# Sparse attention: both matrix products as three f32r passes over split operands, and the value product two key blocks behind the transposes

## The edit

Queries, keys, values and the transposed probabilities are each split into a high part (a ScalarE copy, rounded to f32r) and a low part (a VectorE subtraction). Both products become three f32r passes, hi*hi, hi*lo, lo*hi, instead of one fp32 matmul; the transposes stay fp32. The value product runs two key blocks behind its transpose instead of one, with three buffers of split probabilities. VectorE loses the small scaling of the maximum: the reduction now works on the logits with factor -SCALE and a minimum.

```diff
+    LAG, PT = 2, 3
...
-        prT = sb("prT", [P, 2, GH, P])
-        mx, nm, sm, rs = (sb(n, [P, NT * N_HEADS]) for n in ("mx", "nm", "sm", "rs"))
+        pT_hi, pT_lo = (sb(n, [P, PT, GH * P], F32R) for n in ("pT_hi", "pT_lo"))
+        q_hi, q_lo = (sb(n, [P, 2, N_HEADS, P], F32R) for n in ("q_hi", "q_lo"))
+        k_hi, k_lo = (sb(n, [P, N_KV, S], F32R) for n in ("k_hi", "k_lo"))
+        v_hi, v_lo = (sb(n, [P, NT, N_KV * HEAD_DIM], F32R) for n in ("v_hi", "v_lo"))
+        nm, sm, rs = (sb(n, [P, NT * N_HEADS]) for n in ("nm", "sm", "rs"))
...
+        def part_of(n, part):
+            b, g = groups[n]
+            base = sum(x + 1 for x, _ in groups[:n])
+            return base, range(part * (b + 1 + LAG) // GH, (part + 1) * (b + 1 + LAG) // GH)
...
                 def logits(n):
                     b, hd = heads[n]
                     if n >= 2:
-                        pe.wait_ge(max_ready, n - 1)
+                        pe.wait_ge(nm_ready, n - 1)
+                    if hd == 0:
+                        pe.wait_ge(q_lo_set, b + 1)
+                    if n in (0, GH):
+                        pe.wait_ge(k_lo_set, n // GH + 1)
                     for c in range(0, LENS[b], BANK):
                         m = min(BANK, LENS[b] - c)
-                        last = nc.tensor.matmul(pq[:, n % 2, c:c + m], qT[:, hd, b * P:(b + 1) * P], kT[:, hd // GH, c:c + m], start=True, stop=True)
+                        last = three_passes(nc, pq[:, n % 2, c:c + m], [x[:, b % 2, hd] for x in (q_hi, q_lo)], [x[:, hd // GH, c:c + m] for x in (k_hi, k_lo)], True, True)
                     last.then_inc(q_sum, 1)
...
-                    for i in range(part * (b + 2) // GH, (part + 1) * (b + 2) // GH):
+                    for i in steps:
                         m = base + i
                         if i <= b:
                             if m >= 2:
-                                pe.wait_ge(pT_ready, m - 1)
+                                pe.wait_ge(pT_lo_set, m - 1)
                             for r in range(GH):
                                 last = nc.tensor.transpose(pt[:, m % 2, r * P:(r + 1) * P], pr[:, n % 2, r, i * P:(i + 1) * P], core.ident[:])
                             last.then_inc(p_turned, 1)
-                        if i:
-                            pe.wait_ge(pT_ready, m)
-                            last = nc.tensor.matmul(po[:, n % 2], v[:, i - 1, g * HEAD_DIM:(g + 1) * HEAD_DIM], prT[:, (m - 1) % 2].rearrange("p r n -> p (r n)"), start=i == 1, stop=i == b + 1)
-                            if i == b + 1:
+                        if i >= LAG:
+                            key = i - LAG
+                            pe.wait_ge(pT_lo_set, base + key + 1)
+                            if n == 0:
+                                pe.wait_ge(v_lo_set, 1)
+                            if g == 0 and key == NT // 2:
+                                pe.wait_ge(v_lo_set, 2)
+                            last = three_passes(nc, po[:, n % 2], [x[:, key, g * HEAD_DIM:(g + 1) * HEAD_DIM] for x in (v_hi, v_lo)], [x[:, (base + key) % PT] for x in (pT_hi, pT_lo)], key == 0, key == b)
+                            if key == b:
                                 last.then_inc(pv_sum, 1)
...
+                def split_q(b):
+                    if b >= 2:
+                        act.wait_ge(q_sum, N_HEADS * (b - 1))
+                    nc.scalar.copy(q_hi[:, b % 2], qT[:, :, b * P:(b + 1) * P]).then_inc(q_hi_set, 1)
                 def keep_part(n, part):
                     b, g = groups[n]
-                    base = sum(x + 1 for x, _ in groups[:n])
-                    for i in range(part * (b + 2) // GH, (part + 1) * (b + 2) // GH):
+                    base, steps = part_of(n, part)
+                    for i in steps:
                         if i <= b:
-                            keep_turned(base + i)
+                            m = base + i
+                            act.wait_ge(p_turned, m + 1)
+                            nc.scalar.copy(pT_hi[:, m % PT], pt[:, m % 2]).then_inc(pT_hi_set, 1)
+                split_q(0)
+                nc.scalar.copy(k_hi[:, 0], kT[:, 0]).then_inc(k_hi_set, 1)
+                nc.scalar.copy(k_hi[:, 1], kT[:, 1]).then_inc(k_hi_set, 1)
+                nc.scalar.copy(halves(v_hi, 0), halves(v, 0)).then_inc(v_hi_set, 1)
                 for n in range(len(groups) + 1):
                     for r in range(GH):
                         if n:
@@ -2146,21 +2171,44 @@
                             hn = GH * n + r
                             act.wait_ge(nm_ready, hn + 1)
                             if n >= 2 and r == 0:
                                 act.wait_ge(pv_sum, n - 1)
-                            nc.scalar.activation(pr[:, n % 2, r, 0:LENS[b]], lg[:, hn % 2, 0:LENS[b]], ACT.Exp, bias=nm[:, hn:hn + 1], scale=SCALE, accum_out=sm[:, hn:hn + 1]).then_inc(exp_ready, 1)
+                            nc.scalar.activation(pr[:, n % 2, r, 0:LENS[b]], lg[:, hn % 2, 0:LENS[b]], ACT.Exp, bias=nm[:, hn:hn + 1], scale=-1.0, accum_out=sm[:, hn:hn + 1]).then_inc(exp_ready, 1)
+                            if g == 0 and r == 0 and b + 1 < NT:
+                                split_q(b + 1)
+                            if n == 2 and r == 1:
+                                nc.scalar.copy(halves(v_hi, 1), halves(v, 1)).then_inc(v_hi_set, 1)
             @block.vector
             def _(dve):
                 vec = nc.vector
-                dve.wait_ge(consts, 32)
-                dve.wait_ge(cleared, 1)
+                def split_q(b):
+                    dve.wait_ge(q_hi_set, b + 1)
+                    vec.tensor_tensor(q_lo[:, b % 2], qT[:, :, b * P:(b + 1) * P], q_hi[:, b % 2].bitcast(F32), ALU.subtract).then_inc(q_lo_set, 1)
+                def split_k(g):
+                    dve.wait_ge(k_hi_set, g + 1)
+                    vec.tensor_tensor(k_lo[:, g], kT[:, g], k_hi[:, g].bitcast(F32), ALU.subtract).then_inc(k_lo_set, 1)
+                def split_v(c):
+                    dve.wait_ge(v_hi_set, c + 1)
+                    vec.tensor_tensor(halves(v_lo, c), halves(v, c), halves(v_hi, c).bitcast(F32), ALU.subtract).then_inc(v_lo_set, 1)
+                def split_part(n, part):
+                    b, g = groups[n]
+                    base, steps = part_of(n, part)
+                    for i in steps:
+                        if i <= b:
+                            m = base + i
+                            dve.wait_ge(pT_hi_set, m + 1)
+                            vec.tensor_tensor(pT_lo[:, m % PT], pt[:, m % 2], pT_hi[:, m % PT].bitcast(F32), ALU.subtract).then_inc(pT_lo_set, 1)
...
+                split_q(0)
+                split_k(0)
+                split_k(1)
+                dve.wait_ge(consts, 32)
+                dve.wait_ge(cleared, 1)
+                for n in range(len(groups) + 1):
                     for r in range(GH):
-                        hn = GH * n + r
-                        dve.wait_ge(q_sum, hn + 1)
-                        if hn >= 2:
-                            dve.wait_ge(exp_ready, hn - 1)
-                        vec.tensor_tensor_reduce(lg[:, hn % 2, 0:LENS[b]], pq[:, hn % 2, 0:LENS[b]], add, 1.0, -3.0e38, ALU.add, ALU.max, mx[:, hn:hn + 1]).then_inc(max_ready, 1)
-                        dve.wait_ge(max_ready, hn + 1)
-                        vec.tensor_scalar(nm[:, hn:hn + 1], mx[:, hn:hn + 1], -SCALE, None, ALU.mult).then_inc(nm_ready, 1)
-                        if r:
-                            finish(hn - 1)
-                    finish(GH * n + GH - 1)
+                        if n < len(groups):
+                            b, g = groups[n]
+                            add = causal[:, b, 0:LENS[b]] if b < PICK else bias[:, AT[b]:AT[b] + LENS[b]]
+                            hn = GH * n + r
+                            dve.wait_ge(q_sum, hn + 1)
+                            if hn >= 2:
+                                dve.wait_ge(exp_ready, hn - 1)
+                            vec.tensor_tensor_reduce(lg[:, hn % 2, 0:LENS[b]], pq[:, hn % 2, 0:LENS[b]], add, -SCALE, 3.0e38, ALU.add, ALU.min, nm[:, hn:hn + 1]).then_inc(nm_ready, 1)
+                        if n:
+                            split_part(n - 1, r)
+                        if n < len(groups):
+                            if r:
+                                finish(hn - 1)
+                            if n == 0 and r == 1:
+                                split_v(0)
+                            if g == 0 and r == 1 and b + 1 < NT:
+                                split_q(b + 1)
+                            if n == 2 and r == 2:
+                                split_v(1)
+                    if n < len(groups):
+                        finish(GH * n + GH - 1)
                     if n:
                         keep_out(n - 1)
-                keep_out(len(groups) - 1)
...
```

(43 more changed lines are left out.)

## The program it belongs to

```python
# one block of 128 queries; sel holds the chosen keys of each query
k_sel = jax.vmap(lambda kk, ii: kk[ii])(k, sel)
v_sel = jax.vmap(lambda vv, ii: vv[ii])(v, sel)
logits = jnp.einsum('btgrd,btkgd->btgrk', qg, k_sel).astype(jnp.float32) * scale
logits = jnp.where(valid[:, :, None, None, :], logits, -jnp.inf)
prob = jax.nn.softmax(logits, axis=-1).astype(v.dtype)
o = jnp.einsum('btgrk,btkgd->btgrd', prob, v_sel)
```

## Where the time went without the edit

| what | before |
|---|---|
| median of three runs | 2926.3 us (2925.27 to 2928.93) |
| profiled execution: its own time / its span | 2925.29 us / 2923.5 us |
| TensorE matmul busy, whole span | 2668.8 us (91%) |
| VectorE busy, whole span | 1888.3 us (65%) |
| ScalarE busy, whole span | 1530.9 us (52%) |
| mean granted TensorE clock | 0.954 |
| the attention stage, first to last instruction | 1859.95 to 2034.4 us |

### Its profile

How to read it: one execution, slowest core, us unless ns; L and a number is a source line. 1 busy time by engine, 2 the same in 40 slices (tenths; PEclk the granted TensorE clock), 3 DMA queues, 4 the chain that set the end, 5 groups by cost and what they waited for, 6 DMA issues and landing times. The chain is left out here.

```text
span 2923.5 us, 31462 instructions
## 1 busy us (share of the span) xinstructions
PE 2668.8 (91%) x11906; PEld 2070.4 (71%) x11906; DVE 1888.3 (65%) x2550; ACT 1530.9 (52%) x1707; POOL 178.3 (6%) x158
## 2 busy tenths in 40 slices
PE   6999989983999999988989998698957999999998
PEld 5888868773888888876855443354846888888877
DVE  4112233446899888976443888664267889889964
ACT  4122120122787788765333555455126887887864
POOL 0000000001111111100000000100001111111100
PEclk8999989996999999998999999799978999999999
DMA  3222253225999999985011000001047999999851
GB/s 145 104 80 105 77 194 101 73 67 214 356 383 386 386 384 379 373 325 204 27 42 58 1 29 1 10 1 51 7 169 278 385 378 377 383 388 387 336 222 51
DMA packets 129541, 578.62 MB, mean 198 GB/s; under 512 B 28912, under 2 KB 32880, under 8 KB 74736
## 3 DMA queue, kind: packets, MB, share of 16 engines
q1 hardware_dynamic: 110096, 543.02, 48.7%
q0 software_dynamic: 19296, 33.60, 3.1%
HBM read 549.28 MB, written 63.96 MB: 210 GB/s over the span
## 5 line engine op out<-in xcount | busy, mean ns | idle before, releaser
L1340 DVE TENSOR_TENSOR exp_w_lo<-experts_raw,exp_w_hi 128x2048 fp32r<-128x2048 f32 x400 | 909.3, 2289 | 147.2 <-ACT exp_w_hi L1337 144.9
L1337 ACT CAST exp_w_hi<-experts_raw 128x2048 fp32r<-128x2048 f32 x400 | 762.3, 1913 | 185.7 <-PE exp_ph L355 89.9
L353 PE MATMUL exp_ph<-exp_w_hi,exp_xT_hi 128*128 128x512 f32 x1200 | 477.3, 398 | 5.7 <-DVE exp_xT_lo L1328 5.5
L355 PE MATMUL exp_ph<-exp_w_hi,exp_xT_lo 128*128 128x512 f32 x1200 | 470.7, 392 | 0.0
L354 PE MATMUL exp_ph<-exp_w_lo,exp_xT_hi 128*128 128x512 f32 x1200 | 470.1, 392 | 0.0
L353 PE MATMUL exp_py<-exp_w_hi,exp_small 128*128 128x512 f32 x672 | 270.9, 403 | 16.5 <-DVE exp_small L1334 8.3
L355 PE MATMUL exp_py<-exp_w_hi,exp_small 128*128 128x512 f32 x672 | 265.4, 395 | 0.0
L353 PEld LDWEIGHTS exp_ph<-exp_w_hi,exp_xT_hi 128*128 128x128 f32 x1200 | 227.9, 190 | 52.7 <-DVE exp_xT_lo L1328 6.7
L354 PE MATMUL exp_py<-exp_w_lo,exp_small 128*128 128x512 f32 x672 | 265.0, 394 | 0.0
L355 PEld LDWEIGHTS exp_ph<-exp_w_hi,exp_xT_lo 128*128 128x128 f32 x1200 | 227.0, 189 | 48.7
L354 PEld LDWEIGHTS exp_ph<-exp_w_lo,exp_xT_hi 128*128 128x128 f32 x1200 | 227.3, 189 | 45.2
(11 more groups left out here) (334 smaller groups left out, 3909.3 us busy)
## 6 DMA issues: line engine op xcount, KB each, us to landing
experts_raw<-in_moe_w SPq DMA_DIRECT2D x400, 1024.0 KB, 7.8
gm_in_chunks<-in_a_w_in SPq DMA_DIRECT2D x8, 2048.0 KB, 8.6
gmlp_rows<-gin_act_out SPq DMA_DIRECT2D x64, 256.0 KB, 2.0
gout_v<-gmlp_rows SPq DMA_DIRECT2D x16, 512.0 KB, 5.0
gout_u<-gmlp_rows SPq DMA_DIRECT2D x16, 512.0 KB, 3.9
gout_raw<-in_a_w_out SPq DMA_DIRECT2D x16, 512.0 KB, 8.8
xn_rows<-ffn_xn SPq DMA_DIRECT2D x16, 512.0 KB, 2.6
experts_raw<-in_ple_w_gate SPq DMA_DIRECT2D x8, 1024.0 KB, 7.1
```

Source lines behind the costliest of these rows:

```text
L353: nc.tensor.matmul(out, x[0], w[0], start=first, stop=False)
L355: return nc.tensor.matmul(out, x[1], w[0], start=False, stop=last)
L1337: return nc.scalar.copy(w_hi[:, slot], raw[:, source])
L1340: return nc.vector.tensor_tensor(w_lo[:, slot], raw[:, source], w_hi[:, slot].bitcast(F32), ALU.subtract)
```

## Measured

Change in run time: +0.23%.

The kernel after took 2935.05 us (median of 9 runs, 2933.73 to 2937.13) against 2928.93 us before (median of 9 runs, 2925.27 to 2931.81). The ratio is 1.0023, with a 95% interval of 1.0014 to 1.0032: slower by about 6 us. The profiled execution of after took 2935.99 us, its span is 2934.1 us.

What follows compares the result with a forecast made beforehand. The prediction took TensorE to bound most of the attention stage before, and VectorE its middle after the change. First blocks +8, middle -6 and last products 0 gave +2 us, so 2928.5 us, range 2917 to 2940.

Steps and rivals of the forecast that it cites:

- The saving on TensorE: Attention-stage products: three f32r passes take 0.68 us against 0.86, saving 0.18 on each of 144 products, 26 us less.
- VectorE as the new bound of blocks 3 to 7: Middle stretch: VectorE's 111 us of work exceeds TensorE's 101; with waits the stretch takes 116, 6 less than before.
- The first blocks: First three blocks: VectorE rises from 26.9 to about 41 us; the stretch ends near 45 instead of 36, 8 more.
- The last products: Last group of the stage, products only: gains 1.4 us and loses about 1 to the added split.
- The granted clock: TensorE's clock in the attention stage: already 1.00 in the middle, said to matter little where VectorE bounds.
- +8 - 6 + 0: Forecast stage change: 8 us more in the first blocks, 6 less in the middle, 0 in the last products; +2 us.
- practically unchanged: Whole kernel: 2928.5 us, within 0.2% of the time before, given a chance of 0.42.
- The strongest way to a faster kernel: Deeper lag fills VectorE's idle time; stage falls from 174.5 us to 158 and about 10, total near 2920; faster: 0.25.

## Looking back

### Why the prediction was right in its range and low in the first blocks

**Main cause.** The change moves work from TensorE to VectorE in a stage where only the later blocks are bound by TensorE. TensorE's busy time in the stage fell by 10.8 us (164.3 to 153.5; where it bound, by 14.2), VectorE's rose by 46.5 (106.4 to 153.0). The first three blocks, where TensorE was busy for 29.7 of 36.3 us, grew by 12.9 us, and blocks 3 to 7 gave back only 5.0. VectorE's 72 subtractions of the probabilities made the difference: with them taken out, together with TensorE's waits for them, and the matmuls left, blocks 3 to 7 gave back 15.1 us, the stage shrank by 19.3 and the kernel ran at 0.9964 of the kernel before. Part of the loss is where this work stands: with the normalization moved ahead of the subtractions, and the work the same, the first three blocks and blocks 3 to 7 together were 3.2 us shorter, of the 8.2 that the stage had lost, and the whole kernel ran at 1.0009 of the kernel before, with 1 inside the interval. Part is TensorE's granted clock, which the forecast had at nothing; how much, no run separates in the first blocks.

**The saving on TensorE: right.** I took 0.18 us a product from the pitches (the distance from start to start) of one fp32 product and three f32r passes. From one set of transposes to the next it became 1.13 us instead of 1.30. The Trainium skill, "FP8 and Floating Point Precision", section "TensorE Precision Notes", has true FP32 as four passes through the array. The trace comes near it: 0.86 us for an fp32 product of 512 columns is 3.7 times the 0.23 of one f32r pass.

**VectorE as the new bound of blocks 3 to 7: right in the length, only half in the mechanism.** I forecast 111 us of VectorE work and 101 of TensorE work in a stretch of 116; it is 105.0 and 105.9 in 116.7. So neither engine bounds alone. With the same work, but the value product only one key block behind its transpose (and one buffer fewer), the stretch took 127.8 us: how the two engines wait for each other sets the length as much as the work does. VectorE's part was too high for two reasons. I counted each subtraction at 0.65 us, near its record of 0.69, but consecutive ones start 0.60 us apart. And I took only 3 us for the small scalings that went away, where the kernel before had 6.0 in these blocks:

```profile
L2180 DVE TENSOR_SCALAR att_nm<-att_mx 128x1 f32<-128x1 f32 x39 | 6.0, 154 | 1.4
```

TensorE's part was 5 too low; the likely reason, not tested, is that the record of a pass is longer than its pitch (0.39 against 0.23 us), so that every stop of TensorE adds a drawn-out end to its busy time. That the length still came out at 116 is in part luck.

**The first blocks: the step that failed.** I forecast that "with half of its old idle time it ends near 45 instead of 36: 8 more". They took 49.1 us, 12.9 more. The work was not underestimated (41 forecast, 37.7 measured); the waits were. I let VectorE fill half of its idle 9.4 us, while they grew to 11.4. VectorE runs in order, and the new subtraction stands between a head's reduction and the next normalization. There it waits for four transposes and a ScalarE copy behind them: 6.7 us of such waits in the first three blocks. Two things that I had at nothing lengthen them. Seven of the ten sets of transposes ran at half clock, and twice ScalarE first copied the queries of the next block (waits of 1.49 and 0.86 us), though I had said that its large copies would not bound. The start is 2.1 us later, as q and k have to be split first; that I had at 3. Moving the normalization ahead of the subtractions took 2.3 us off these blocks.

**The last products: right in number, by luck.** I took no change, a gain of 1.4 us less about 1 for the added split, and they grew by 0.3 us. In the kernel that had more TensorE work in the first three blocks only, the same instructions ran at full clock and took 15.1 us, 1.3 less than before the change. In the changed kernel a spell at half clock (mean 0.90) took 1.6 us of that back.

**The granted clock: the other step that failed.** I held that it "matters little where VectorE bounds". The clock of the first blocks fell from 0.85 to 0.68. With TensorE fed repeated logits and idle transposes it was back at 0.86, and these blocks took 50.9 us, which looks as if the clock cost nothing. But that kernel kept TensorE busy for 9 us more, in part with logits that stand ahead of the transposes. Its block 3, with the instructions of the changed kernel and no more, took 20.8 us at a clock of 0.84 against 18.7 at 1.00. So one spell at half clock cost 2.1 us there and 1.6 in the last products, although TensorE is not busy throughout in either.

**The sum.** +8 - 6 + 0 was forecast for the stage, +12.9 - 5.0 + 0.3 came. 2928.5 us was forecast and 2935.05 measured, inside the range of 2917 to 2940. Of the 6.5 us between them, 2.6 are due to the kernel before, which took 2928.93 us beside the changed one and not the 2926.3 that I started from. I called the likeliest outcome "practically unchanged", and it is slower by 0.23%, just outside that band. The strongest way to a faster kernel, VectorE's idle time filled completely, didn't come: it is idle for 29.6 of 182.6 us.

**What stays open.** Each product alone in three passes left the total where it was (0.9999 and 0.9998) and the stage about 3 us shorter; how much of that is the folded scaling wasn't measured. Why the two together cost the first blocks 12.9 us, where the halves cost 4.0 and 3.4, is shared between VectorE's work, its waits and the clock (0.68 with both, 0.82 with either) in parts that no run separates.

### What to carry to other kernels

Trading one fp32 product for three f32r passes saved about a fifth of the product's time on TensorE (0.68 us instead of 0.86), and the price was a subtraction on VectorE for every tile made inside the stage. Sum both engines for each stretch, and count the trade as a gain only where TensorE bounds and VectorE has that much idle time. Where two changes each fit into the slack of the same engine, the two together may not: either half alone was neutral here, and the two together were slower by 0.23%. On an engine that runs in order, put what is surely ready (the normalization of the head before) ahead of what waits for a chain of two other engines; here that was worth at most about 3 us. And test a suspicion on the clock without adding work to the chain in question: compare stretches with equal instructions at two clocks.

### What the runs showed of the hardware

**The order of ScalarE's table load changed.** Before, the stage began with the table load (ScalarE's loading of the table for the exponential), while ScalarE had nothing to do. With the copies of q, k and v at its head the load stands behind them, in the chain to the first exponential. The timeline of ScalarE in after:

```profile
1860.72 1.04 ACT L2150 CAST att_q_hi<-at_qT 128x1024 fp32r<-128x1024 f32 x1 [6.95 <-PEq L105]
...
1863.56 1.04 ACT L2164 CAST att_v_hi<-at_v 128x1024 fp32r<-128x1024 f32 x1
...
1864.62 1.28 ACT L2175 ACT_TABLE_LOAD   x1
...
1865.91 0.40 ACT L2175 ACTIVATE att_pr<-att_lg,att_nm 128x128 f32<-128x128 f32 x1
```

The first reduction had its minimum at 1865.65, so the load cost about 0.25 us here. The Trainium skill, "ScalarE: Activation LUTs", section "What ACT_TABLE_LOAD costs", states about 1283 ns for the load; the 1.28 us of this row agree. The same section adds a drain of about 1380 ns to a switch of table; no such time stands beside the load here, where the copy ends at 1864.60 us and the exponential starts 0.01 us behind the load.

**The granted clock fell inside the stage, after gaps of TensorE, but not each time.** In the last products TensorE stood 0.80 and then 0.96 us, and ran at half clock (1.2 GHz) for some microseconds: the passes of one product start 0.43 us apart, then 0.23 again.

```profile
2032.24 1.12 PE L2125 MATMUL att_pt<-ident,att_pr 128*128 128x128 f32 x4 [0.96 <-DVE att_pT_lo L2204]
...
2033.58 0.63 PE L354 MATMUL att_po<-att_pT_lo,att_v_hi 128*128 128x512 f32 x1
...
2034.01 0.63 PE L355 MATMUL att_po<-att_pT_hi,att_v_lo 128*128 128x512 f32 x1
...
2035.70 0.39 PE L354 MATMUL att_po<-att_pT_lo,att_v_hi 128*128 128x512 f32 x1
...
2035.93 0.39 PE L355 MATMUL att_po<-att_pT_hi,att_v_lo 128*128 128x512 f32 x1
```

In the kernel with more TensorE work in its first blocks the same instructions had gaps of 0.81 and 0.96 us and stayed at full clock:

```profile
2033.41 0.66 PE L2127 MATMUL att_pt<-ident,att_pr 128*128 128x128 f32 x4 [0.96 <-DVE att_pT_lo L2208]
```

Its last products took 15.1 us, those of after 16.7.

**A second block of lag was worth more than I had thought.** With one block of lag and two buffers nearly the same work took 127.8 us in blocks 3 to 7 instead of 116.7 (106.3 us on VectorE against 105.0, 109.8 on TensorE against 105.9). The way from a transpose over the ScalarE copy and the VectorE subtraction to the value product did not hide behind one block.
